# A hybrid attention block on eight cores: two spreads done as transposes, squares added one by one, and gate units and gate sums moved later

**Trace summary.** One profiled execution on the slowest core, in us unless ns is written; L12 is line 12 of the kernel. 1 busy time (PEld: TensorE's weight loads), 2 busy tenths in 40 slices (PEclk: granted clock), 3 DMA queues, 4 the chain that ended last, 5 costly groups with the idle time before them and its releaser, 6 DMA issues.

```text
span 166.9 us, 2572 instructions; the slowest of 8 cores (163.5 to 166.9 us)
## 1 busy us (share of the span) xinstructions
PE 156.6 (94%) x978; PEld 119.7 (72%) x978; DVE 113.8 (68%) x218; ACT 73.9 (44%) x119; POOL 29.2 (18%) x35
## 2 busy tenths in 40 slices
PE   7999897999999999999899899999999999999960
PEld 5788885888888887785485668687788686688640
DVE  2447789999999860159989929989999225831052
ACT  3565435554566327695412239581202330674020
POOL 6500010000000105000005252338005310000001
PEclk9999999999999999999999999999999999999996
DMA  3899999999999993797673999972998187400001
GB/s 93 224 341 235 337 331 339 340 326 329 362 327 311 328 317 132 216 293 249 202 298 135 287 287 284 346 307 73 288 300 345 30 308 294 119 6 4 4 0 63
DMA packets 10253, 39.26 MB, mean 235 GB/s; under 512 B 1153, under 2 KB 1153, under 8 KB 9346
## 3 DMA queue, kind: packets, MB, share of 16 engines
q1 hardware_dynamic: 10242, 39.10, 72.1%
HBM read 38.83 MB, written 0.26 MB: 234 GB/s over the span
## 4 chain that ended last, share of the span: by engine, by line
PE 59%; issue 18%; DMA 10%; SPq 3%; POOL 3%; DVE 2%; ACT 2%; POOLq 0%; DVEq 0%; ACTq 0%
PE bank L1039 20%; PE bank L982 20%; DMA mod_in<-mod_t 10%; PE bank L1015 6%; POOL w_lo L400 3%; PE bank L1056 3%; PE bank L990 3%; SPq L333 2%; DVE mod_in L634 1%; PE bank L1109 1%; PE bank L1071 1%; ACT w_hi L420 1%; PE bank L1092 1%; PE bank L1125 1%; PE bank L1023 1%
## 5 line engine op out<-in xcount | busy, mean ns | idle before, releaser
L400 POOL TENSOR_TENSOR w_lo<-raw,w_hi 128x1024 fp32r<-128x1024 f32 x8 | 20.2, 2534 | 55.5 <-ACT w_hi L420 55.5
L1039 PE MATMUL bank<-w_lo,h_hi 128*128 128x512 f32 x64 | 25.6, 401 | 0.8 <-POOL w_lo L400 0.8
L420 ACT ACTIVATE w_hi<-raw 128x1024 fp32r<-128x1024 f32 x16 | 17.0, 1060 | 18.4 <-DMA raw<-w_units 14.9
L1039 PE MATMUL bank<-w_hi,h_hi 128*128 128x512 f32 x64 | 25.0, 390 | 0.0
L1039 PE MATMUL bank<-w_hi,h_lo 128*128 128x512 f32 x64 | 25.0, 390 | 0.0
L634 DVE CUSTOM_DVE_ANT_0 mod_in<-mod_in,c_act,x_all 128x1024 f32<-128x1024 f32 x16 | 19.9, 1276 | 0.8 <-DMA mod_in<-mod_t 0.8
L1015 PE MATMUL bank<-raw,h_own 128*64 128x256 f32 x160 | 18.4, 382 | 0.0
L1015 PEld LDWEIGHTS bank<-raw,h_own 128*64 128x64 f32 x160 | 11.1, 137 | 6.8 <-issue 1.8
L1039 PEld LDWEIGHTS bank<-w_lo,h_hi 128*128 128x128 f32 x64 | 12.0, 188 | 5.2 <-issue 1.6
L982 PE MATMUL bank<-h_hi,w_hi 128*128 128x512 f32 x56 | 14.1, 393 | 1.3 <-ACT h_hi L450 1.3
L1039 PEld LDWEIGHTS bank<-w_hi,h_hi 128*128 128x128 f32 x64 | 12.0, 188 | 2.6
(11 more groups left out here) (144 smaller groups left out, 232.2 us busy)
## 6 DMA issues: line engine op xcount, KB each, us to landing
raw<-w_units SPq DMA_DIRECT2D x44, 512.0 KB, 8.8
mod_in<-mod_t SPq DMA_DIRECT2D x7, 1024.0 KB, 16.4
raw<-gate_t SPq DMA_DIRECT2D x8, 512.0 KB, 7.7
x_all<-x_in SPq DMA_DIRECT2D x2, 512.0 KB, 8.1
mod_in<-mod_t SPq DMA_DIRECT2D x2, 512.0 KB, 11.0
x_all<-x_in SPq DMA_DIRECT2D x1, 544.0 KB, 5.4
x_all<-x_in SPq DMA_DIRECT2D x2, 256.0 KB, 9.1
raw<-w_units SPq DMA_DIRECT2D x2, 256.0 KB, 13.4
```

Of the source, the lines that this page charges most:

```text
L400: g.tensor_tensor(lo_of(w), raw_of("w", w), hi_of(w).bitcast(F32), ALU.subtract).then_inc(s_wlp, 1)
L420: a.activation(hi_of(w), raw_of("w", w), ACT.Copy).then_inc(s_whi, 1)
L1039: ins = t_.matmul(bank[j][:, :], h[:, kk, j * P:(j + 1) * P], src[:, k * SEQ:(k + 1) * SEQ], start=(kk == 0 and n == 0), stop=(kk == KC - ...
```

**Timings so far.**

- time, median of 3 runs: 172.49 us (169.86 to 173.65)
- the profiled execution's own time: 168.81 us
- its span on the slowest core: 166.9 us (163.5 to 166.9 over the cores)
- TensorE matmul busy: 156.6 us (94%)
- VectorE busy: 113.8 us (68%)
- ScalarE busy: 73.9 us (44%)
- GpSimd busy: 29.2 us (18%)
- DMA: 39.26 MB, mean 235 GB/s
- chain that ended last: PE 59%, issue 18%, DMA 10%, SP's queue 3%, POOL 3%, DVE 2%, ACT 2%

**Task.**

```python
mod = silu(c) @ w_mod + b_mod
shift, scale, gate = split(mod, 3)
h = rmsnorm(x, norm_gain) * (1 + scale) + shift
q_a, k_a, v_a, f_logit, g_a, q_b, k_b, v_b, q_i, k_i, w_i, g_b = split(h @ w_in)
log_f = log_sigmoid(f_logit + b_forget)
# 8 heads: causal attention, logits + cumsum(log_f)[t] - cumsum(log_f)[s]
y_a = fox_attention(q_a, k_a, v_a, log_f) * silu(g_a)
# 8 heads: index score = sum_h w_i[h] * relu(q_i[h] . k_i); each query keeps its 128 best keys
# (out of the causal ones), softmax over them with a slope per head
y_b = dsa_attention(q_b, k_b, v_b, q_i, k_i, w_i) * silu(g_b)
x = x + gate * (concat(y_a, y_b) @ w_out)
out = rmsnorm(x, final_gain)
```

**Patch.**

- `GATE_BEHIND`: the gate units lie later in the ring; ahead of value unit 2 there is one gate unit instead of four.
- The last four squares are added with one addition behind the last square instead of two.
- VectorE's order: the split of value unit 1 goes ahead of gate sum 0; gate sums 1 and 2 move behind the third round of the top-8 search; the first two index additions go ahead of the forget steps; the other gate sums move later, the last behind the last round.
- The spread of the inverse root and that of the gate are issued as transposes instead of matmuls against the identity.

```diff
--- before.py
+++ after.py
@@ -67,8 +67,8 @@
 HI = 8
 MODS = 4
 
-GATE_BEHIND = {W_NO["v0", 1]: [0, 1, 2], W_NO["qb", 3]: [3], W_NO["v0", 2]: [4], W_NO["v0", 3]: [5], W_NO["v1", 0]: [6],
-               W_NO["ga", 3]: [7]}
+GATE_BEHIND = {W_NO["v0", 1]: [0], W_NO["v0", 2]: [1, 2], W_NO["v0", 3]: [3, 4], W_NO["v1", 0]: [5], W_NO["ga", 3]: [6],
+               W_NO["v1", 1]: [7]}
 
 
 def plan_ring():
@@ -659,9 +659,9 @@
             v.memset(c_row[0:C_ROW, :], 0.0).then_inc(s_czero, 1)
             silu(0)
             silu(1)
-            for n, (into, other) in enumerate(((0, 1), (2, 3), (0, 2), (4, 5), (6, 7), (4, 6))):
-                dve.wait_ge(s_sq, (2, 4, 4, 6, 8, 8)[n])
-                if n in (2, 5):
+            for n, (into, other) in enumerate(((0, 1), (2, 3), (0, 2), (4, 5), (4, 6), (4, 7))):
+                dve.wait_ge(s_sq, (2, 4, 4, 6, 7, 8)[n])
+                if n in (2, 4, 5):
                     dve.wait_ge(s_acc, n)
                 v.tensor_tensor(sq[:, into, :], sq[:, into, :], sq[:, other, :], ALU.add).then_inc(s_acc, 1)
             mod_sum(0, 1)
@@ -832,42 +832,40 @@
             mask_front()
             forget_in()
             weight_columns()
+            split_lo(W_NO["v0", 1])
             gate_sum(0)
-            split_lo(W_NO["v0", 1])
-            gate_sum(1)
-            forget()
             accumulate(0)
             accumulate(1)
-            gate_sum(2)
+            forget()
             accumulate(2)
             accumulate(3)
             score_rows()
             topk_round(0)
             topk_round(1)
-            gate_sum(3)
             for n in range(3):
                 forget_mask(n)
             topk_round(2)
+            gate_sum(1)
+            gate_sum(2)
+            forget_mask(3)
             topk_round(3)
-            gate_sum(4)
-            forget_mask(3)
             mask_logits(0)
             mask_logits(1)
             invert(0)
             invert(1)
             topk_round(4)
+            gate_sum(3)
             topk_round(5)
-            gate_sum(5)
+            gate_sum(4)
             mask_logits(2)
             mask_logits(3)
             invert(2)
             invert(3)
-            gate_sum(6)
+            gate_sum(5)
             topk_round(6)
             topk_round(7)
             topk_round(8)
-            gate_sum(7)
-            widen_gate()
+            gate_sum(6)
             topk_round(9)
             topk_round(10)
             topk_round(11)
@@ -875,6 +873,8 @@
             topk_round(13)
             topk_round(14)
             topk_round(15)
+            gate_sum(7)
+            widen_gate()
             selected()
             gate_mul(0)
             for n in range(QT):
@@ -950,8 +950,7 @@
 
             pe.wait_ge(s_rstd, 1)
             for j in range(QT):
-                ins = t_.matmul(bank[R_BANK][:, j * P:(j + 1) * P], rstd[:, j:j + 1].broadcast_to([P, P]),
-                                ident[:, :], start=True, stop=True)
+                ins = t_.transpose(bank[R_BANK][:, j * P:(j + 1) * P], rstd[:, j:j + 1].broadcast_to([P, P]), ident[:, :])
             ins.then_inc(s_r, 1)
             keep_warm(5)
             pe.wait_ge(s_ab, 1)
@@ -1166,8 +1165,8 @@
                 pe.wait_ge(s_gw, 1)
                 pe.wait_ge(s_min, PAIRS)
                 for q in range(QT):
-                    ins = t_.matmul(bank[G_BANK][:, q * P:(q + 1) * P], gate_w[:, q, :, :].rearrange("p a i -> p (a i)"),
-                                    ident[:, :], start=True, stop=True)
+                    ins = t_.transpose(bank[G_BANK][:, q * P:(q + 1) * P], gate_w[:, q, :, :].rearrange("p a i -> p (a i)"),
+                                       ident[:, :])
                 ins.then_inc(s_gb, 1)
 
             for m in range(4):
```

**Estimate beforehand.** Transfers set the time until 27 us, the tensor engine bounds it from there. Terms of 0.55, 0.81 and 0.5 us sum to 1.9 us, 1.1% of 172.49 us; predicted 170.4 us, range 167.6 to 172.6 us.

**Effect.** The kernel now needs 1.0% less time.

The kernel after takes 167.6 us (median of 4 runs, 166.8 to 168.4), the kernel before 171.2 us over its 4 runs of that comparison. The ratio is 0.990, with a 95% interval of 0.986 to 0.994. It compares fast runs alone: two of the four runs before, 172.5 and 173.7 us, were in the chip's slower state, and the other two took 168.8 and 169.9 us. The profiled execution has a span of 165.5 us on its slowest core (162.6 to 165.5 us over the eight); before it was 166.9 us (163.5 to 166.9).

The account below looks back on a forecast made before the run.

Parts of the forecast that it names:

- The start: Ahead of 23 us: earlier squares' sum (about 0.7 us) and shorter inverse-root spread (1.13 to 0.60 us) worth nothing, transfer-bound.
- The wait for the first index addition: Products of index heads 2 and 3: the addition moves ahead of gate sum 1 and the forget steps, closing 0.55 us.
- The wait for value unit 2: Value unit 2's low part: fewer gate units ahead in the ring, load issued some 2.7 us sooner, gaining 0.81 us.
- The gate's spread: Near the end: transposes shorten the spread from 1.13 to 0.60 us, gaining 0.5 us if the tensor engine is busy.
- The way to the other side: Last key unit loaded at 105 us, ready about 117.5; slipping 4 us gives 174.6 us; slower by over 2%: chance 0.04.

**Why the prediction was right in sign and range, and where a step failed.**

**The main cause.** The kernel became 1.0% faster because TensorE no longer waits between 65 and 140 us. The waits that went are those for the low part of value unit 2 (0.7 to 1.4 us on seven of eight cores), for the first index addition (0.5 to 0.9 us on three) and for the last forget mask (1.7 us on one). The stretch from its first product for the core's own rows to its last instruction was 96.0 to 97.5 us on the eight cores before and is 95.2 us on all eight after. With the new vector order and the new ring alone, the spreads and the squares left as they were, it was 95.25 us on all eight, with a ratio of 0.994 (0.991 to 0.996). With the spreads and the squares alone it was 96.0 to 97.0 us, with a ratio of 1.000 (0.997 to 1.003).

**The size.** The forecast was a gain of 1.9 us or 1.1%, and a time of 170.4 us within 167.6 to 172.6 (1.9 us off 172.5 would be 170.6). Measured were 1.0% and 167.6 us, at the very end of that range. The time is 2.8 us below the forecast because of its base: the kernel before took 168.8 and 169.9 us in the runs that the ratio uses, and 169.2 us as a median of 26 later runs, not 172.5 us. That the share was met is in part luck: of the terms 0.55, 0.81 and 0.5 us, the third was worth nothing, the first two came in full only on some cores, and waits that the forecast did not know of went too. The stretch shows a gain of 1.3 us in the mean of the cores and 1.5 us on the slowest.

**The start, held to be worth nothing: right for the time, too broad in its reason.** One addition fewer behind the last square and a spread of 0.62 instead of 1.13 us left the start of the stretch where it was: 63.9 and 64.0 us in the mean in the two profiled kernels with them, 63.7 to 64.2 us in the five without. On the slowest core of the kernel before, a transfer of modulation weights set it, as the forecast said, and on the slowest core after likewise. But on six other cores of the kernel before the chain went through the sum of the squares, so a little could be won there: the earliest start of any core was 62.4 and 62.65 us with these parts, and 62.7 to 63.1 us without.

**The wait for the first index addition, 0.55 us: right, but for three cores of eight.** It stood in the profile of cores 0, 1 and 5 only, with 0.5 to 0.9 us. It is gone on all of them, and was gone on all with the new order alone.

**The wait for value unit 2, 0.81 us: right in size, half wrong in its cause.** The forecast laid it to the unit's late load alone. Its load was issued 14.8 us behind the start of the stretch on the slowest core before, and 12.2 us after, so the 2.7 us forecast for that were right to 0.1. But in the trace of the kernel before GpSimd's split of this unit took 3.2 to 3.9 us on five cores, because the fourth gate sum ran on VectorE at the same time; at its usual 2.4 us it would have been over before TensorE wanted it on all five (on the slowest by less than 0.1 us). With that gate sum alone moved to a later place, the split took 2.4 us on all cores and three cores lost every wait of the middle, while three others still waited 0.7 to 0.9 us for a unit that landed late. The row was there to be seen on the slowest core: this split had taken 3.22 us where others of its form took 2.4.

**The gate's spread, 0.5 us: wrong, this term failed.** Its tensor work did fall from 1.06 to 0.60 us, but the next values do not wait for it. They need the last copy of the value tiles by ScalarE, which ends just ahead of them (148.62 us, values at 148.72 us), so 0.35 us of idle time opened and 0.04 us was left, 95.25 against 95.21 us. The forecast had named the condition, that TensorE is busy there. It was busy, but with work that filled a wait. With the two spreads and the squares alone changed, the stretch stayed at 96.0 to 97.0 us and the ratio was 1.000.

**What the forecast left out** made up for that. On core 0 of the kernel before, two gate sums on VectorE ran into two splits on GpSimd and took 2.77 and 2.47 us instead of 1.27; the last forget mask came late and the first logits waited 1.67 us. No such wait is on any core after. A forecast from the slowest core alone could not see it.

**The way to the other side did not come.** The forecast feared that the last key unit, loaded at 105 us and ready at 117.5 us, would be late. It is indeed loaded late, at 104.3 us. But it landed within 6 us instead of 8.8: ScalarE split it from 110.1 us, GpSimd was through with it and the next unit by 116.7 us, and TensorE began with it at 117.8 us without a wait. That margin is kept by the new ring; with the new order in the old ring the load was issued at 108.0 us on one core, and TensorE waited there for its low part 1.4 us.

**Open.** The full change measured 0.990 and its order and ring alone 0.994, with intervals that overlap. They also stand on different runs of the kernel before. The traces show only 0.04 us between the two kernels, so whether the spreads and squares add anything by way of the start isn't settled beyond the 0.3% of their own interval. Nor is the whole of the time accounted for: 1.0% is 1.7 us, and the stretch shows 1.3 us in the mean; the interval of the ratio, 0.6 to 1.4%, holds both.

**What to carry to other kernels.**

Order on an engine and order in a shared ring of buffers are one decision: here the new order alone gave 1.000 and the new ring alone took 185.8 us instead of 168.4, and only both together gave 0.990 to 0.994. When a row of one engine takes longer than its like (3.2 to 3.9 us where 2.4 is usual), look at what ran on the other engines at that time before blaming its input. And ask of a shortened step whether the next one waits for it, or for something that ends at the same time; and read the waits of all cores, as the slowest core of one execution shows only one of eight sets of waits.

**What the runs showed of the hardware.**

- A gate sum (two SBUF inputs, 1.27 us alone) and a GpSimd split (2.4 us alone) hardly overlapped: on one core the sum took 2.77 us and ended 1.1 us behind the split, on another the split took 3.87 us and ended 2.2 us behind the sum. GpSimd's record had begun 0.38 us ahead of the sum's when it lost and 0.68 us ahead when it won, so to have the earlier record is not enough for it to win.
- Two VectorE operations with one SBUF input of 512 columns, a copy and a scalar operation, took 2.47 and 2.58 us beside GpSimd's splits on one core, and 0.43 and 0.41 us where no split ran.
- A spread of a column by four float32 transposes took 0.60 to 0.62 us, and by matmuls against the identity 1.06 to 1.13 us in eight passes.
- In the kernel with the new ring alone, TensorE idled for 10.7 us up to 90.0 us; its granted clock was 0.57 of full speed from 87 to 95 us, and 1.00 from 95 to 105 us. Four index products right behind the idle time took 2.08 us instead of 1.13.
